# Centred feed-forward output rows in block 2, and the layer norms behind them without a mean

## The chip, the cores and the metric

The kernel runs on one core of one Trainium2 chip. The core has a matrix engine (TensorE, PE), and VectorE (DVE), ScalarE (ACT), GpSimd (POOL) and SyncE (SP, which here only issues DMAs). Each engine runs its own instruction stream in order, and the streams meet at semaphores. The metric is the device time of one execution in microseconds, as the median over runs; less is better.

## The reference, cut to what matters

A first block (two hybrid attention layers, not touched here) hands 256 tokens of width 1024 to a second block of two layers. Each of these is feed-forward, norm, attention mixer, norm, feed-forward, norm:

```python
D_MODEL, D_FF, DEPTH = 1024, 2816, 2
ALPHA = (2.0 * DEPTH) ** 0.25

def layer_norm(x, g, b):
    mu = jnp.mean(x, axis=-1, keepdims=True)
    var = jnp.mean(jnp.square(x - mu), axis=-1, keepdims=True)
    return (x - mu) * lax.rsqrt(var + LN_EPS) * g + b

def swiglu_2(x, w_in, w_out):
    h = x @ w_in
    gate, up = h[..., :D_FF], h[..., D_FF:]
    return (jax.nn.silu(gate) * up) @ w_out

for l in range(DEPTH):
    x = layer_norm(ALPHA * x + 0.5 * swiglu_2(x, ffn1_w_in[l], ffn1_w_out[l]), ln_g[l, 0], ln_b[l, 0])
    mix = hybrid_mixer(x, ...)
    x = layer_norm(ALPHA * x + mix, ln_g[l, 1], ln_b[l, 1])
    x = layer_norm(ALPHA * x + 0.5 * swiglu_2(x, ffn2_w_in[l], ffn2_w_out[l]), ln_g[l, 2], ln_b[l, 2])
```

The mean over the features of `x @ w_out` is `x` times the row means of `w_out`, so a `w_out` whose rows have mean zero gives a product whose mean is zero. The mean of `ALPHA * x` can be taken before the feed-forward ends.

## The kernel before

Activations lie transposed: the residual is `h`, 8 tiles of 128 features by 256 tokens, in fp32. A product in fp32 is made of three products of rounded halves, hi·hi, lo·hi and hi·lo, accumulated in PSUM.

**Weights.** They come as panels of 128 x 2048 fp32, one after another through three slots. SP loads a panel into `raw`; ACT copies it rounded into `whi` (`split_act`, L575); DVE (first 1280 columns) and POOL (the other 768) subtract `whi` from `raw` into `wlo` (`split_lo`, L584). PE waits for all three (`open_panel`). A slot of `raw` is loaded again when both subtractions are done, a slot of `whi` is written again when PE has used its panel. Each engine's program calls `step(p)`, which does its part of the split of the panel two ahead, in between its other work.

**A feed-forward (FFN)** of block 2 has 33 panels; there are four FFNs. With p0 as its first panel, p0 and p0+1 are hidden panels (gate and up of 128 hidden features), and then groups follow of two hidden panels and one output panel; p0+32 is a last output panel. The output panels p0+4, 7, ..., 31 and 32 are 11 per FFN, each 2 x 1024 columns: two tiles of 128 hidden rows by all 1024 outputs. The outputs accumulate in four PSUM banks over the whole FFN. `body` is a turn of six panels (two groups); turns run in a loop, whose code is the same for each turn. Block 1's FFNs have their last turn written out (`last=True`), which lets other work be put into it (`mids` on PE, a function between two of its panels).

**The start of an FFN.** Its input is a norm's output. The first six hidden panels don't wait for the norm: they run on raw operands (`xd`), and gate and up are scaled by the norm's 1/std behind PSUM (`gs`, `us`, L2716 and L2717). PE waits for `us` before it overwrites the bank. Meanwhile ACT and DVE make the normed operands `xh_n` (L1954) and `xl_n` (L2704), tile by tile, in between their steps of the split.

**The end of an FFN.** PE runs p0+32 output tile by output tile. DVE makes `u` = 2·ALPHA·h + PSUM (L3290) as tiles end; PE sums `u` over the features by products with a matrix of ones (`layer_means`, L1115); ACT copies the mean out of PSUM (L2306); DVE subtracts it from the eight tiles (L3182, or L3174 where a raw start follows); ACT squares (L642), PE sums the squares (L634), ACT takes the root (L647), DVE the reciprocal (L658). Behind ffn1 and behind the last FFN the norm is finished before anything else; behind ffn2 of layer 0 the next FFN starts raw (L2685 makes its operands) and PE fills its wait for them with ten products of zeros (L854). POOL adds the norm's bias to `h` (L3326).

Of the kernel before, what the change touches and what calls it, by code (L numbers as in the profile page):

```python
# [129 lines left out]
def program(nc, a, out, known):  # L130

    signals = {}
    with ExitStack() as stack:
# [38 lines left out]
        gate_ready, merged = sem("gate_ready"), sem("merged")  # L172

# [148 lines left out]
        tiny, o = at(o, "tiny", [P, 8])  # L322
        top = max(top, o)
# [209 lines left out]
        for l in range(L):  # L533
            base["ffn1", l] = ffn_panels(a["ffn1_w_in_2"][l], a["ffn1_w_out_2"][l])
            base["win2", l] = line(*[full(a["w_in_2"][l], 8, 256 * j, 256) for j in WIN2_ORDER])
            base["out2", l] = line(*[full(a["w_out_2"][l], 8, 256 * j, 256) for j in range(4)])
            base["ffn2", l] = ffn_panels(a["ffn2_w_in_2"][l], a["ffn2_w_out_2"][l], last=l == L - 1)
        N_PANELS = len(sizes)

# [26 lines left out]
        def split_act(act, p0, per=0, it=0, turns=1):  # L566
# [128 lines left out]
        def wait_raw(eng, tag, k):  # L695
# [3 lines left out]
            elif tag[0] == "norm2":  # L699
                eng.wait_ge(*dve_done.at((("out", tag[1]), "ev", k)))  # L700
            else:
                eng.wait_ge(*dve_done.at((tag, "d", k)))
# [122 lines left out]
        def _(pe):  # L825
# [181 lines left out]
            def ffn(tag, p0, t0, ops, last=False, fresh=None, evacuated=None, mids=None, tz=None, means=False):  # L1007
# [56 lines left out]
                def output(p, per, it, pair_end, step, s_, final=False):  # L1064
# [3 lines left out]
                    for j, n in ([(j, n) for n in range(8) for j in range(2)] if final else [(j, n) for j in range(2) for n in range(8)]):  # L1068
# [41 lines left out]
                output(p0 + 32, 0, 0, t0 + 22, 0, 0, final=True)  # L1110

# [504 lines left out]
            for l in range(L):  # L1616
                for which in (1, 2):
# [212 lines left out]
        def _(act):  # L1830
# [1731 lines left out]
```

## Time and profile before

| | |
|---|---|
| time, median of 3 runs | 2949.33 us (2944.74 to 2956.79) |
| profiled execution | 2939.85 us, span of its trace 2938.1 us |
| PE busy | 2798.4 us, 95% |
| DVE busy | 1466.6 us, 50% |
| ACT busy | 1251.1 us, 43% |
| POOL busy | 1086.8 us, 37% |
| read from HBM | 414.78 MB, mean 142 GB/s |

The busy time of an engine is an average over stages with different limits, so it does not say which engine a stage waits for; a timeline of that stage does. In a timeline a row is one instruction, or several alike (x8), with its start and its time; an end in square brackets is how long the engine stood idle before it and whose work released it. The four FFNs of block 2 start at about 1836, 2182, 2382 and 2728 us and end at about 2034, 2382, 2582 and 2938 us.

### The profile page before, as it was taken

The page shows a single profiled execution, that of the slowest core. Times are in us where ns is not written, and L with a number is a line of the kernel's source. Part 1 is how long each engine was busy: PE and PEld are TensorE (multiplying, and loading weights), DVE is VectorE, ACT ScalarE, POOL GpSimd, SP SyncE. Part 2 cuts the span into 40 slices and gives each one's busy share as a digit, 9 for nine tenths or more (in the row PEclk, how much of TensorE's full clock was granted, in tenths as well). Part 3 has the DMA queues.
Part 4 walks back from the last instruction along what each step waited for, and adds up shares of the span by engine and source line. Part 5 has one row for each costly group of instructions (what it writes and reads, how often), then busy time and mean ns, then how long its engine had stood idle before and what let it go on. Part 6 is the DMA issues. An engine that isn't in the chain of part 4 may idle for free. (4 is left out here: it accounts for less than half of the span.)

```text
span 2938.1 us, 53465 instructions
## 1 busy us (share of the span) xinstructions
PE 2798.4 (95%) x20983; PEld 2512.7 (86%) x20983; DVE 1466.6 (50%) x2543; ACT 1251.1 (43%) x1876; POOL 1086.8 (37%) x461
## 2 busy tenths in 40 slices
PE   7999999999999999999999999999889999988998
PEld 5667677788899999776889999998789999977998
DVE  3553543433633534655445655734756365366634
ACT  3321233433444544432355544544544454445543
POOL 0102020122355454211325354454526536533463
PEclk9999999999999999999999999999999999999999
DMA  6563343233466566311426666664326556632563
GB/s 220 169 210 99 115 128 96 68 96 107 131 197 187 175 186 178 93 46 44 98 65 181 179 201 185 180 194 143 115 77 187 181 155 197 193 101 60 157 200 101
DMA packets 574910, 418.12 MB, mean 142 GB/s; under 512 B 36694, under 2 KB 552476, under 8 KB 574748
## 3 DMA queue, kind: packets, MB, share of 16 engines
q1 hardware_dynamic: 574748, 415.88, 47.8%
q8 instruction: 112, 1.84, 0.3%
q14 instruction: 50, 0.41, 0.0%
HBM read 414.78 MB, written 2.88 MB: 142 GB/s over the span
## 5 line engine op out<-in xcount | busy, mean ns | idle before, releaser
L584 POOL TENSOR_TENSOR wlo<-raw,whi 128x768 fp32r<-128x768 f32 (+2 forms) x357 | 986.0, 2764 | 1613.0 <-ACT whi L575 1612.7
L584 DVE TENSOR_TENSOR wlo<-raw,whi 128x1280 fp32r<-128x1280 f32 (+2 forms) x357 | 540.0, 1513 | 535.6 <-ACT whi L575 534.7
L575 ACT ACTIVATE whi<-raw 128x2048 fp32r<-128x2048 f32 (+2 forms) x357 | 650.3, 1823 | 281.8 <-PE psum L1073 127.7
L607 PE MATMUL psum<-xh_n,whi 128*128 128x256 f32 (+3 forms) x2400 | 687.8, 287 | 18.5 <-DVE rtmp L3207 9.0
L608 PE MATMUL psum<-xl_n,whi 128*128 128x256 f32 (+3 forms) x2400 | 677.6, 282 | 0.0
L609 PE MATMUL psum<-xh_n,wlo 128*128 128x256 f32 (+3 forms) x2400 | 677.5, 282 | 0.0
L607 PEld LDWEIGHTS psum<-xh_n,whi 128*128 128x128 f32 (+2 forms) x2400 | 454.2, 189 | 39.1 <-issue 21.2
L609 PEld LDWEIGHTS psum<-xh_n,wlo 128*128 128x128 f32 (+2 forms) x2400 | 455.3, 190 | 3.1
L608 PEld LDWEIGHTS psum<-xl_n,whi 128*128 128x128 f32 (+2 forms) x2400 | 455.1, 190 | 2.9
L1071 PE MATMUL psum<-hidh,whi 128*128 128x256 f32 x1232 | 344.4, 280 | 0.7 <-DVE hidl L2738 0.7
L1073 PE MATMUL psum<-hidh,wlo 128*128 128x256 f32 x1232 | 342.7, 278 | 0.0
L1072 PE MATMUL psum<-hidl,whi 128*128 128x256 f32 x1232 | 342.7, 278 | 0.0
L1073 PEld LDWEIGHTS psum<-hidh,wlo 128*128 128x128 f32 x1232 | 232.7, 189 | 0.0
L1071 PEld LDWEIGHTS psum<-hidh,whi 128*128 128x128 f32 x1232 | 231.3, 188 | 1.2 <-issue 1.0
L1072 PEld LDWEIGHTS psum<-hidl,whi 128*128 128x128 f32 x1232 | 232.1, 188 | 0.2
L1969 ACT ACTIVATE sg<-psum 128x256 f32<-128x256 f32 x124 | 47.6, 384 | 331.6 <-PE psum L609 331.6
L607 PE MATMUL psum<-xh,whi 128*128 128x512 f32 (+2 forms) x424 | 156.7, 370 | 3.1 <-DVE xl L3092 3.1
L2734 DVE TENSOR_TENSOR hidf<-sg,psum 128x256 f32<-128x256 f32 x124 | 52.2, 421 | 205.1 <-ACT sg L1969 205.1
L608 PE MATMUL psum<-xl,whi 128*128 128x512 f32 (+2 forms) x424 | 152.9, 361 | 0.0
L609 PE MATMUL psum<-xh,wlo 128*128 128x512 f32 (+2 forms) x424 | 152.6, 360 | 0.0
L1018 PE MATMUL psum<-xd,whi 128*128 128x258 f32 (+1 forms) x480 | 144.2, 300 | 6.8 <-DVE us L2717 6.1
L1020 PE MATMUL psum<-xd,whi 128*128 128x258 f32 (+1 forms) x480 | 135.7, 283 | 0.0
(385 smaller groups left out, 5108.6 us busy)
## 6 DMA issues: line engine op xcount, KB each, us to landing
raw<-in_ffn_w_in SPq DMA_DIRECT2D x176, 512.0 KB
raw<-in_w_in SPq DMA_DIRECT2D x136, 512.0 KB
raw<-in_w_ffn_in SPq DMA_DIRECT2D x132, 512.0 KB
raw<-in_w_mod SPq DMA_DIRECT2D x96, 512.0 KB
raw<-in_ffn_w_out SPq DMA_DIRECT2D x88, 512.0 KB
raw<-in_w_ffn_out SPq DMA_DIRECT2D x66, 512.0 KB
raw<-in_w_out SPq DMA_DIRECT2D x40, 512.0 KB
raw<-in_w_a_o SPq DMA_DIRECT2D x16, 256.0 KB
```

The source lines that it names most:

```text
L575: act.activation(whi[slot][:, 0:size], raw[r % 3][:, 0:size], ACT.Copy).then_inc(hi_ready, 1)
L584: eng.tensor_tensor(wlo[slot][:, c0:c1], raw[raw_at[p0] % 3][:, c0:c1], whi[slot][:, c0:c1].bitcast(F32), ALU.subtract).then_inc(sem_, 1)
L607: pe.matmul(dst, sh, mh, start=start and n == 0, stop=False, skip_group_check=True)
L608: pe.matmul(dst, sh, ml, start=False, stop=False, skip_group_check=True)
L609: last = pe.matmul(dst, sl, mh, start=False, stop=n == len(pairs) - 1, skip_group_check=True)
L1018: pe.matmul(dst, w[0][:, k, :], xr_h, start=k == 0, stop=False, skip_group_check=True)
L1020: m = pe.matmul(dst, w[0][:, k, :], xr_l, start=False, stop=k == 7, skip_group_check=True)
L1071: pe.matmul(dst, hi[:, w0:w0 + P], hidh[:, s_, j, :], start=False, stop=False, skip_group_check=True)
L1072: pe.matmul(dst, hi[:, w0:w0 + P], hidl[:, s_, j, :], start=False, stop=False, skip_group_check=True)
L1073: m = pe.matmul(dst, lo[:, w0:w0 + P], hidh[:, s_, j, :], start=False, stop=False, skip_group_check=True)
L1969: act.activation(sg[:, c, :], bank[4 + c][:, 0:S], ACT.Silu).then_inc(silu_done, 1)
L2734: dve.tensor_tensor(hidf[:, c, :], sg[:, c, :], bank[4 + c][:, S:2 * S], ALU.mult).then_inc(hid_done, 1)
```

## The change

1. For the 44 output panels of block 2 (`centred`), ACT's one copy of 2048 columns becomes two of 1024, scaled by -1/1024 and with their sum over the row written to `row_mean`, a wait of ACT for itself, and two more passes of 1024 that write `whi` as the rounded weight plus `row_mean`. DVE's subtraction of 1280 columns becomes two of 1024, (raw + row_mean) - whi, which cover the whole panel. POOL's subtraction of 768 columns becomes one of 128 x 2 into an unused tile.
2. In the last turn, written out for all four FFNs now, POOL adds the eight tiles of `h` into one (`total`), PE multiplies it by ones (`residual_mean`), ACT copies the mean out of PSUM, and POOL subtracts it from the eight tiles. DVE's `u` waits for that (`centred`).
3. Behind the FFNs `layer_means`, ACT's copy of the mean, and DVE's eight subtractions are gone. Squares start on `u`; PE sums the first two tiles of squares within the last output panel. Behind ffn2 of layer 0 the raw operands are made from `u` within the last output panel, and the products of zeros are gone; POOL's bias there is added as before.

```diff
+        centred = [base[name, l] + j for l in range(L) for name in ("ffn1", "ffn2") for j in (*range(4, 32, 3), 32)]
...
+            if p0 in centred:
+                halves = [slice(0, D), slice(D, 2 * D)]
+                for j, c in enumerate(halves):
+                    m = act.activation(whi[slot][:, c], raw[r % 3][:, c], ACT.Copy, scale=-1.0 / D, accum_out=row_mean[:, slot, j:j + 1])
+                m.then_inc(rows_averaged, 1)
+                act.wait_ge(rows_averaged, it * (per // 3) + (centred.index(p0) + 1))
+                for j, c in enumerate(halves):
+                    m = act.activation(whi[slot][:, c], raw[r % 3][:, c], ACT.Identity, bias=row_mean[:, slot, j:j + 1])
+                m.then_inc(hi_ready, 1)
...
@@ split_dve, split_pool
+                dve.wait_ge(hi_ready, it * per + (p0 + 1))
+                for j in range(2):
+                    c = slice(D * j, D * j + D)
+                    m = dve.scalar_tensor_tensor(wlo[slot][:, c], raw[raw_at[p0] % 3][:, c], row_mean[:, slot, j:j + 1], whi[slot][:, c].bitcast(F32),
+                                                 ALU.add, ALU.subtract)
+                m.then_inc(lo_ready, 1)
...
+                pool.tensor_tensor(idle[:, 2 * (p0 % 3):2 * (p0 % 3) + 2], row_mean[:, p0 % 3, :], row_mean[:, p0 % 3, :], ALU.subtract).then_inc(lo_ready_pool, 1)
...
@@ PE's ffn
-                        if final and means and j == 1 and n in (3, 5):
-                            layer_means(tag, (n - 3, n - 2))
-                    if final and means:
-                        layer_means(tag, (4, 5, 6, 7))
+                        if final and squared and j == 1 and n == 5:
+                            pe_sum(pe, tag, 8, ln_bank(tag) + 1, slice(0, S), (0, 1))
+                    if final and squared:
+                        pe_sum(pe, tag, 8, ln_bank(tag) + 1, slice(0, S), range(2, 8))
...
+            def residual_mean(tg):
+
+                pe.wait_ge(*pool_done.at((tg, "total", 7)))
+                pe.matmul(bank[ln_bank(tg)][:, 0:S], ones[:], sq[:, 0, 0:S], start=True, stop=True).then_inc(*pe_done.tick((tg, "mean", 7)))
...
-                    if prev != "final":
+                    if prev[0] == "out2":
                         zero_products(1, 10)
-                    ffn(tg, base[tg], FT * site[0], (xh, xl, slice(0, S)), last=last, fresh=prev, tz=RAW * (site[0] - 2), means=True)
+                    ffn(tg, base[tg], FT * site[0], (xh, xl, slice(0, S)), last=True, fresh=prev, tz=RAW * (site[0] - 2),
+                        mids=lambda: residual_mean(tg), squared=which == 1 or last)
                     site[0] += 1
-                    if which == 1 or last:
-                        pe_sum(pe, tg, 8, ln_bank(tg) + 1, slice(0, S))
...
@@ ACT: a turn's extra work; layer_norm_act
+                if tag[0] != "ffn":
+                    return (None, None, lambda: layer_mean_act(tag), None)
...
-                layer_mean_act(tg)
                 act_squares(act, tg, [h[:, k, 0:S] for k in range(8)], slice(0, S), 1 if tg[0] == "out2" else 2, D, ln_bank(tg) + 1,
-                            lambda k: act.wait_ge(*dve_done.at((tg, "d", k))))
+                            lambda k: act.wait_ge(*dve_done.at((tg, "u", k))))
...
@@ DVE: layer_norm_dve, the end of an FFN
-                dve.wait_ge(*act_done.at((tg, "mean")))
-                for k in range(8):
-                    dve.tensor_tensor(h[:, k, 0:S], h[:, k, 0:S], rtmp[:, 0, :], ALU.subtract).then_inc(*dve_done.tick((tg, "d", k)))
...
-                    ffn(tg, base[tg], FT * site[0], last, RAW * (site[0] - 2), prev)
+                    ffn(tg, base[tg], FT * site[0], True, RAW * (site[0] - 2), prev)
                     site[0] += 1
-
-                    if prev != "final":
-                        dve.wait_ge(*pool_done.at((prev, "h", 7)))
+                    follows_raw = which == 2 and not last
+
                     for k in range(8):
                         accumulated(tg, k)
+                        dve.wait_ge(*pool_done.at((tg, "centred", k)))
                         dve.scalar_tensor_tensor(h[:, k, 0:S], h[:, k, 0:S], 2 * ALPHA, bank[k // 2][:, S * (k % 2):S * (k % 2) + S],
                                                  ALU.mult, ALU.add).then_inc(*dve_done.tick((tg, "u", k)))
+                        if follows_raw:
+                            raw_lo(tg, k - 1) if k else raw_bias_lo(tg)
+                    if follows_raw:
+                        raw_lo(tg, 7)
                     step(base[tg] + 32)
-                    if which == 1 or last:
+                    if not follows_raw:
                         layer_norm_dve(tg, last)
-                    else:
-                        layer_norm_raw(tg)
...
@@ POOL
+            def residual_total(tag, norm, ks):
+
+                for k in ks:
+                    if k == 1:
+                        if norm == "final":
+                            pool.wait_ge(*dve_done.at(((norm, "norm"), "lo", 7)))
+                        else:
+                            pool.wait_ge(*pool_done.at((norm, "h", 7)))
+                    else:
+                        pool.wait_ge(*pool_done.at((tag, "total", k - 1)))
+                    pool.tensor_tensor(sq[:, 0, 0:S], h[:, 0, 0:S] if k == 1 else sq[:, 0, 0:S], h[:, k, 0:S], ALU.add
+                                       ).then_inc(*pool_done.tick((tag, "total", k)))
+
+            def residual_centred(tag):
+
+                pool.wait_ge(*act_done.at((tag, "mean")))
+                for k in range(8):
+                    pool.tensor_tensor(h[:, k, 0:S], h[:, k, 0:S], rtmp[:, 0, :], ALU.subtract).then_inc(*pool_done.tick((tag, "centred", k)))
...
+                        if norm is not None and j in (0, 1):
+                            residual_total(tag, norm, (6, 7) if j else range(1, 6))
+                        if norm is not None and j == 4:
+                            residual_centred(tag)
                 step(p0 + 32)
```

ACT at the start of ffn1 of layer 1; `whi0_52` of the panel after `hidh` is p0+4, and then p0+7. Before:

```order
L1973 ACTIVATE sg_127<-gs_148,tiny_150 128x256
L1975 ACTIVATE hidh_128<-hidf_126 128x256
L575 ACTIVATE whi0_52<-raw0_49 128x2048
L1954 ACTIVATE xh_n_61<-h_58,par_63 128x256 x2
...
L1973 ACTIVATE sg_127<-gs_148,tiny_150 128x256
L1975 ACTIVATE hidh_128<-hidf_126 128x256
L575 ACTIVATE whi0_52<-raw0_49 128x2048
L1954 ACTIVATE xh_n_61<-h_58,par_63 128x256 x2
```

Now:

```order
L2011 ACTIVATE sg_127<-gs_148,tiny_150 128x256
L2013 ACTIVATE hidh_128<-hidf_126 128x256
L582 ACTIVATE whi0_52,row_mean_151<-raw0_49 128x1024 x2
L586 ACTIVATE whi0_52<-raw0_49,row_mean_151 128x1024 x2
L1992 ACTIVATE xh_n_61<-h_58,par_63 128x256 x2
...
L2011 ACTIVATE sg_127<-gs_148,tiny_150 128x256
L2013 ACTIVATE hidh_128<-hidf_126 128x256
L582 ACTIVATE whi0_52,row_mean_151<-raw0_49 128x1024 x2
L586 ACTIVATE whi0_52<-raw0_49,row_mean_151 128x1024 x2
L1992 ACTIVATE xh_n_61<-h_58,par_63 128x256 x2
```

Four passes of 1024 stand where one of 2048 stood, ahead of the same `xh_n`.

DVE at the end of ffn1 of layer 0, from the loop's end (L145) or the last turn to the reciprocal. Before:

```order
L584 TENSOR_TENSOR wlo1_56<-raw1_50,whi1_53 128x1280
L145 REGISTER_ALU
L145 COMPARE_AND_BRANCH
L3290 SCALAR_TENSOR_TENSOR h_58<-h_58,psum 128x256 x8
L584 TENSOR_TENSOR wlo2_57<-raw2_51,whi2_54 128x1280
L3182 TENSOR_TENSOR h_58<-h_58,rtmp_140 128x256 x8
L658 RECIPROCAL stat_73<-stat_73 128x256
```

Now:

```order
L609 SCALAR_TENSOR_TENSOR wlo2_57<-raw2_51,row_mean_151,whi2_54 128x1024 x2
L2772 TENSOR_TENSOR hidf_126<-sg_127,psum 128x256
L2776 TENSOR_TENSOR hidl_129<-hidf_126,hidh_128 128x256
L609 SCALAR_TENSOR_TENSOR wlo0_55<-raw0_49,row_mean_151,whi0_52 128x1024 x2
L2772 TENSOR_TENSOR hidf_126<-sg_127,psum 128x256
L2776 TENSOR_TENSOR hidl_129<-hidf_126,hidh_128 128x256
L598 TENSOR_TENSOR wlo1_56<-raw1_50,whi1_53 128x1280
L3325 SCALAR_TENSOR_TENSOR h_58<-h_58,psum 128x256 x8
L598 TENSOR_TENSOR wlo2_57<-raw2_51,whi2_54 128x1280
L688 RECIPROCAL stat_73<-stat_73 128x256
```

The loop's branch is gone from this place, a pair of 1024 columns stands for each output panel, and between the split and the reciprocal no subtraction of `rtmp` is left.

POOL at the same end. Before:

```order
L584 TENSOR_TENSOR wlo2_57<-raw2_51,whi2_54 128x768
L582 REGISTER_ALU
L584 TENSOR_TENSOR wlo0_55<-raw0_49,whi0_52 128x768
L582 REGISTER_ALU
L584 TENSOR_TENSOR wlo1_56<-raw1_50,whi1_53 128x768
L145 REGISTER_ALU
L145 COMPARE_AND_BRANCH
L584 TENSOR_TENSOR wlo2_57<-raw2_51,whi2_54 128x768
```

Now:

```order
L145 REGISTER_ALU
L145 COMPARE_AND_BRANCH
L620 TENSOR_TENSOR idle_152<-row_mean_151 128x2
L3376 TENSOR_TENSOR sq_74<-h_58 128x256
L3376 TENSOR_TENSOR sq_74<-sq_74,h_58 128x256 x4
L598 TENSOR_TENSOR wlo0_55<-raw0_49,whi0_52 128x768
L3376 TENSOR_TENSOR sq_74<-sq_74,h_58 128x256 x2
L598 TENSOR_TENSOR wlo1_56<-raw1_50,whi1_53 128x768
L620 TENSOR_TENSOR idle_152<-row_mean_151 128x2 x2
L3383 TENSOR_TENSOR h_58<-h_58,rtmp_140 128x256 x8
L598 TENSOR_TENSOR wlo1_56<-raw1_50,whi1_53 128x768
L598 TENSOR_TENSOR wlo2_57<-raw2_51,whi2_54 128x768
```

The seven sums of `h` stand among the splits of the last turn, and the eight subtractions stand ahead of the splits of the two panels that come after p0+32 (`wlo1_56`, `wlo2_57`).

## Rows read from the trace of the kernel before

**Rows 1.** The head and section 1 of the page.

```profile
span 2938.1 us, 53465 instructions
...
PE 2798.4 (95%) x20983; PEld 2512.7 (86%) x20983; DVE 1466.6 (50%) x2543; ACT 1251.1 (43%) x1876; POOL 1086.8 (37%) x461
```

**Rows 2.** Busy us of PE, PEld, DVE, ACT, POOL; then clock, DMA share, GB/s.

```profile
2440.00:2530.00 90.00, 90.00 (x797) 90.00 (x796) 37.17 (x42) 40.59 (x40) 53.91 (x18) 1.00 0.66 198
...
2383.00:2440.00 57.00, 55.97 (x463) 55.31 (x463) 44.00 (x67) 32.81 (x47) 28.37 (x17) 1.00 0.51 154
```

**Rows 3.** Timeline of PE, end of layer 0's ffn1 (start, us, engine, line).

```profile
2026.69 1.89 PE L1115 MATMUL psum<-h,ones 128*128 128x256 f32 x8
...
2029.97 3.72 PE L634 MATMUL psum<-sq,ones 128*128 128x256 f32 x16 [1.38 <-ACT sq L642]
```

**Rows 4.** Timeline of DVE, same stretch ([idle before <-releaser]).

```profile
2026.89 0.75 DVE L3290 SCALAR_TENSOR_TENSOR h<-h,psum 128x256 f32<-128x256 f32 x2 [1.53 <-PE psum L1073]
...
2027.56 1.49 DVE L584 TENSOR_TENSOR wlo<-raw,whi 128x1280 fp32r<-128x1280 f32 x1
```

**Rows 5.** Timeline of ACT, same stretch.

```profile
2029.50 2.98 ACT L642 ACTIVATE sq<-h 128x256 f32<-128x256 f32 x8 [0.49 <-DVE h L3182]
...
2032.49 1.28 ACT L647 ACT_TABLE_LOAD   x1
...
2033.79 0.47 ACT L647 ACTIVATE stat<-psum,eps 128x256 f32<-128x256 f32 x1
```

**Rows 6.** Timeline of PE, end of ffn2 of layer 0.

```profile
2378.29 1.89 PE L1115 MATMUL psum<-h,ones 128*128 128x256 f32 x8
...
2380.02 2.32 PE L854 MATMUL psum<-zero,ones 128*128 128x512 bf16 x10
...
2382.28 0.36 PE L1018 MATMUL psum<-xd,whi 128*128 128x258 f32 x1
```

**Rows 7.** Timeline of POOL, same stretch and the start behind.

```profile
2362.97 3.15 POOL L584 TENSOR_TENSOR wlo<-raw,whi 128x768 fp32r<-128x768 f32 x1 [3.68 <-ACT whi L575]
...
2368.63 3.15 POOL L584 TENSOR_TENSOR wlo<-raw,whi 128x768 fp32r<-128x768 f32 x1 [2.51 <-ACT whi L575]
...
2401.58 1.83 POOL L584 TENSOR_TENSOR wlo<-raw,whi 128x768 fp32r<-128x768 f32 x1 [4.08 <-ACT whi L575]
```

**Rows 8.** Timeline of ACT, start of ffn1 of layer 1.

```profile
2399.60 1.90 ACT L575 ACTIVATE whi<-raw 128x2048 fp32r<-128x2048 f32 x1
...
2401.40 0.89 ACT L1954 ACTIVATE xh_n<-h,par 128x256 fp32r<-128x256 f32 x2
...
2420.76 1.90 ACT L575 ACTIVATE whi<-raw 128x2048 fp32r<-128x2048 f32 x1
```

**Rows 9.** Timeline of DVE, same stretch.

```profile
2401.93 1.76 DVE L2704 SCALAR_TENSOR_TENSOR xl_n<-h,par,xh_n 128x256 fp32r<-128x256 f32 x1 [0.98 <-ACT xh_n L1954]
...
2404.02 0.41 DVE L2717 TENSOR_TENSOR us<-psum,stat 128x256 f32<-128x256 f32 x1
...
2423.09 2.41 DVE L2704 SCALAR_TENSOR_TENSOR xl_n<-h,par,xh_n 128x256 fp32r<-128x256 f32 x2 [0.59 <-ACT xh_n L1954]
...
2425.42 1.48 DVE L584 TENSOR_TENSOR wlo<-raw,whi 128x1280 fp32r<-128x1280 f32 x1
```

**Rows 10.** Timeline of PE, same stretch.

```profile
2404.57 0.36 PE L1018 MATMUL psum<-xd,whi 128*128 128x258 f32 x1 [1.03 <-DVE us L2717]
...
2427.51 0.28 PE L1071 MATMUL psum<-hidh,whi 128*128 128x256 f32 x1
```

**Rows 11.** Prices: timeline of ACT and of POOL, layer 0's mixer.

```profile
2061.87 0.19 ACT L1874 ACTIVATION_READ_ACCUMULATOR ap__141<-psum,ast 128x1 f32 x1
...
2061.96 0.28 ACT L1878 ACTIVATE ast<-sink,ast 128x1 f32<-128x1 f32 x1
...
2052.83 0.74 POOL L3412 TENSOR_TENSOR rc<-f,cos 128x256 f32<-128x256 f32 x1 [3.87 <-ACT f L2338]
```

**Rows 12.** All uses of line 3191 (ns: least, median, most).

```profile
L3191 DVE SCALAR_TENSOR_TENSOR xl_n<-h,par,xh_n x16: 478/480/486, 2037.1 to 2586.7; 128x256 fp32r<-128x256 f32 x16
```

More of the change, by code:

```diff
@@ L172, in program @@
         gate_ready, merged = sem("gate_ready"), sem("merged")
+        rows_averaged = sem("rows_averaged")
         place = [((nc.sbuf_base + 63) // 64) * 64]
@@ L322, in program @@
         tiny, o = at(o, "tiny", [P, 8])
+        row_mean, o = at(o, "row_mean", [P, 3, 2])
+        idle, o = at(o, "idle", [P, 8])
         top = max(top, o)
@@ L533, in program @@
         for l in range(L):
-            base["ffn1", l] = ffn_panels(a["ffn1_w_in_2"][l], a["ffn1_w_out_2"][l])
+            base["ffn1", l] = ffn_panels(a["ffn1_w_in_2"][l], a["ffn1_w_out_2"][l], last=True)
             base["win2", l] = line(*[full(a["w_in_2"][l], 8, 256 * j, 256) for j in WIN2_ORDER])
             base["out2", l] = line(*[full(a["w_out_2"][l], 8, 256 * j, 256) for j in range(4)])
-            base["ffn2", l] = ffn_panels(a["ffn2_w_in_2"][l], a["ffn2_w_out_2"][l], last=l == L - 1)
+            base["ffn2", l] = ffn_panels(a["ffn2_w_in_2"][l], a["ffn2_w_out_2"][l], last=True)
         N_PANELS = len(sizes)
+        centred = [base[name, l] + j for l in range(L) for name in ("ffn1", "ffn2") for j in (*range(4, 32, 3), 32)]
         def load_raw(sp, parts, r, per, it):
@@ L587, in split_dve @@
         def split_dve(dve, p0, per=0, it=0, turns=1):
+            if p0 in centred:
+                in_range(p0, per, turns)
+                slot = p0 % 3
+                dve.wait_ge(hi_ready, it * per + (p0 + 1))
[4 more added lines that the diff above has]
+                m.then_inc(lo_ready, 1)
+                return
             split_lo(dve, lo_ready, lambda n: (0, dve_cols(n)), p0, per, it, turns)
         def split_pool(pool, p0, per=0, it=0, turns=1):
+            if p0 in centred:
+                in_range(p0, per, turns)
+                pool.wait_ge(hi_ready, it * per + (p0 + 1))
+                pool.tensor_tensor(idle[:, 2 * (p0 % 3):2 * (p0 % 3) + 2], row_mean[:, p0 % 3, :], row_mean[:, p0 % 3, :], ALU.subtract).then_inc(lo_ready_pool, 1)
+                return
             split_lo(pool, lo_ready_pool, lambda n: (dve_cols(n), n), p0, per, it, turns)
@@ L700, in wait_raw @@
                 eng.wait_ge(*dve_done.at((("out", tag[1]), "ev", k)))
+            elif tag[0] == "ffn2":
+                eng.wait_ge(*dve_done.at((tag, "u", k)))
             else:
@@ L1005, in clear_banks, with ffn @@
                     pe.matmul(bank[b][:, 0:32], ones_b, zero[:], start=True, stop=True)
-            def ffn(tag, p0, t0, ops, last=False, fresh=None, evacuated=None, mids=None, tz=None, means=False):
+            def ffn(tag, p0, t0, ops, last=False, fresh=None, evacuated=None, mids=None, tz=None, squared=False):
                 fh, fl, cols = ops
@@ L3331, in ffn @@
                     step(p0 + j)
-                    if norm is not None:
+                    if norm is not None and norm != "final":
                         layer_norm_pool(norm, (2 * j - 8, 2 * j - 7) if j >= 4 else ())
@@ L3399, in _ @@
                 end("pool", ("ffn", l))
-            prev = None
+            prev = "final"
             for l in range(L):
@@ L3431, in _ @@
                     tg = ("ffn%d" % which, l)
-                    ffn(tg, base[tg], last=which == 2 and l == L - 1, norm=prev)
+                    ffn(tg, base[tg], last=True, norm=prev)
                     end("pool", tg)
```

6 lines of the change are left out of this document (4 added, 2 removed).

## The prediction, made before the changed kernel ran

> **What bounds the kernel now.** The page's first section is read first: PE is busy for 2798.4 of 2938.1 us [rows 1], so what the change does to the other engines counts only where PE waits for them. Busy time by stretch comes next. In the middle of an FFN PE is busy for 90.00 of 90 us at full clock, with ACT at 40.59, DVE at 37.17 and POOL at 53.91 [rows 2]: nothing that the others gain or lose there moves the end while they keep ahead. In the 57 us in which an FFN starts PE is busy for 55.97, and DVE for 44.00 [rows 2]: little slack, and the place to look for a loss. Last come the timelines of an FFN's end, where PE waits for the chain of the norm, and of its start.
>
> So the sum has three terms: the ends (a gain), the starts (a loss), and the middles. It is made on the profiled execution (2939.85 us, its span 2938.1), which lies 0.3% below the median of 2949.33; the difference that it gives is put on the median.
>
> **Prices.** A copy of 2048 columns on ACT takes 1.90 us and the next instruction starts 1.80 after it [rows 8]. Eight squares of 256 columns take 2.98 [rows 5], 0.37 each. The line through 1.80 and 0.37 gives about 0.95 for 1024 columns. Reading a row sum out is an instruction of 0.19, with the next 0.09 after its start [rows 11]. A centred split is four passes (3.8), two such reads (0.2 to 0.4), a wait for ACT's own semaphore and two bias operands, for which the trace has no row. I take 0.4 for these together; a wait for another engine's semaphore is 0.49 in rows 5, which bounds the first from above, and zero bounds both from below. That makes 4.5 us (4.0 to 5.2), 2.6 more than before.
>
> DVE: one subtraction of 1280 columns takes 1.49 [rows 4]. The new form has two fp32 tensors in SBUF and a scalar per partition, as line 3191 has, and that takes 480 ns for 256 columns at the median [rows 12]. At the slope of about 1.05 ns a column, between 1280 columns (1.49) and the 0.41 of 256 in rows 9, 1024 columns take 1.25 and the pair about 2.45: 1.0 more. From four times 480 ns a half it would be 1.9, and the pair 3.8; that is the upper bound.
>
> POOL loses a subtraction that takes 1.83 alone and 3.15 where DVE's runs beside it [rows 7]. In PE's clock nothing changes: the middle runs at 1.00 [rows 2].
>
> **The ends.** At the end of layer 0's ffn1 the last means start at 2026.69 and take 1.89, the squares' sums start at 2029.97, and the root (0.47) at 2033.79, so the norm's std is there at 2034.26 [rows 3, 5]. Now PE's last output ends at about the same time: four products of the mean within it (0.24 each by rows 3) are replaced by four of squares, and one product of the residual's mean is added before. DVE's last two `u` end at 2027.64 [rows 4]. ACT's last square then ends near 2028.2, the table load behind it (1.28, rows 5) ends near 2029.5 to 2029.8, and the root near 2030.0 to 2030.3. PE's other sums of squares start at 2026.7, go at 0.23 each [rows 3] and end before the load does, so the load is what is late next. The gain is 4.0 (3.4 to 4.3). Three ends have this form (both ffn1, and the last FFN): 12.0.
>
> Behind ffn2 of layer 0 the means start at 2378.29 and the products of zeros at 2380.02; the raw operands' first product is at 2382.28 [rows 6]. Without means the operand is ready soon after `u`; the earliest is 2377.7, a gain of 4.6. But POOL's parts of the next FFN's first panels now stand behind the eight subtractions from `h`. POOL's part of p0+32 started at 2362.97, that of the next p0 at 2368.63 [rows 7]. Now ACT has two centred splits in a row (p0+31 and p0+32, 2.6 longer each) and the copy of the mean, which makes p0+32 up to 5.2 later, near 2368. Eight subtractions at 0.74, by a row of the same shape [rows 11], are 5.9, one hold by DVE as long as POOL's own 1.83, and the part of 3.15 behind them ends near 2379.2, some 1.5 to 1.7 after PE is ready. I take 2.9 (1.7 to 4.6). The ends together gain 14.9 (12 to 17.5).
>
> **The starts.** At the start of layer 1's ffn1 ACT splits p0+4 at 2399.60, and `xh_n` at 2401.40 follows it [rows 8]. DVE's `xl_n` at 2401.93 takes 1.76 where such an instruction takes 0.48 [rows 9, 12], since POOL's subtraction started at 2401.58 and runs for 1.83 [rows 7]; then `us` at 2404.02, and PE's product at 2404.57, which had waited for 1.03 [rows 10]. Now ACT's split ends 2.6 later, so `xh_n` does too, but POOL no longer holds DVE: `xl_n` is ready at 2404.5 + 0.5, `us` ends near 2405.75, and PE goes on at about 2405.9, 1.3 later. DVE's pair behind it is 1.0 longer, so its queue is 2.3 late. The next output panel, p0+7, is split at 2420.76 [rows 8]; 2.3 later and with 4.5 its `whi` is ready at 2427.55. One `xh_n` (0.45), two `xl_n` (0.4 each, no longer held to 2.41 as in rows 9) and the pair (2.45) follow, to 2431.3. PE wanted it at 2427.51 [rows 10], and DVE's part was ready at 2426.90 then [rows 9], so the slack was 0.6. The start is 3.9 late by this, which holds the 1.3; p0+10 may add 0.3. Behind it ACT and DVE have more than half their time free [rows 2] and get ahead again. I take 4.2 (3.3 to 6), and not below nothing, since work is added to both queues that PE waits for. All four starts have the same order of splits and operands; I take them as equal: 16.8 (13 to 24).
>
> **The middles.** ACT's split costs 2.6 more in every group of three panels, and DVE's 1.0. PE's 90 us hold some 5.5 such groups (48 products for each of three panels), so ACT goes from 40.59 to 55 and DVE from 37.17 to 43 [rows 2]: hidden, price nothing. `raw` slots come free up to 3.6 later, while the queues stand at a share of 0.66 [rows 2]; if DMA fell behind there, PE would show waits in each group, and 0.3 in each of some 40 would make 12 us. In the last turn POOL's sums (seven of 0.74) replace subtractions of 1.83 to 3.15 each; PE's product of the mean may wait up to 0.9 for them, which stands in the range.
>
> **Sum:** -14.9 + 16.8 + 0 = +1.9, by which the profiled execution would take 2941.7. On the median of 2949.3 that is 2951, the forecast.
>
> **Rivals.**
>
> *The starts stay hidden.* PE waited there for only 1.03 [rows 10], and the engines were idle for a quarter of the stretch [rows 2]. If the split of p0+7 can be done in these gaps, only the ends remain: 2949.3 - 14.9 = 2934. For it speaks that `xl_n` is no longer held twice (1.76 and 2.41 for 0.48 and 0.88). Against it: `whi` of p0+7 stands in ACT's queue behind a product's `hidh`, and with 4.5 it can't be there before PE wants it.
>
> *POOL's subtraction of the next hidden panel slips between DVE's two halves.* POOL has nothing to do at an output panel now and reaches p0+5 and p0+8 early; its 1.83 can begin between the halves, as it did ahead of `xl_n` in rows 7 and 9, and DVE waits it out. That adds up to 1.8 to each start (7.2), and by the same lock some 1.5 to each of three ends (4.5): 2951 + 11.7, about 2963. It decides where ACT's next `whi` is ready less than 2.45 after the output panel's. For it: rows 9 show two instructions so held. Against it: ACT's next split takes 1.8, with two `xh_n` ahead of it.
>
> *The new DVE form runs at half rate.* Then a half takes some 2.3 and the pair 4.5, 2.05 more than in the sum, twice in a row at each start (p0+4, p0+7): 4.1 x 4 = 16.4, or 2967. Line 3191 at 480 ns for 256 columns, against 410 to 420 ns for a plain form, speaks against it [rows 9, 12]. The Trainium skill (Vector Engine (DVE) Microarchitecture Reference, Points that are easy to get wrong) says that this form, with two sources in SBUF that aren't bf16, runs at half throughput. By that rule the pair would cost twice the plain rate and the time would be that of this rival; the row of 480 ns, the same form with the same kinds of source, doesn't agree.
>
> **How the numbers follow.** Forecast 0.58, starts hidden 0.17, POOL between the halves 0.18, half rate 0.07. A difference under 0.5% (14.7 us, so between 2934.6 and 2964.1) is about what a measurement of this kernel can't tell from none. The forecast's own range is 2944 to 2962 (the ends' 12 to 17.5 against the starts' 13 to 24). Faster by more: most of the hidden starts (0.10) and 0.03 of the forecast. Slower: half of POOL's case (0.09), most of the half rate (0.05), 0.05 of the forecast by DMA or by later starts. The range, 2932 to 2968, leaves out the outer parts of the rivals.
>
> **What would show it.** In the new trace: the gap between the std of an FFN's end and its last `u` (6.6 before, about 2.5 now); PE's wait for `us` at a start and for the split of p0+7 (1.03 and none before; 2.3 and some 2.6 now); ACT's centred split at 4.5; DVE's halves at 1.25; middles at 100% of PE. The forecast is wrong if p0+7's split is ready before PE asks for it, if a half takes over 1.8, or if PE waits in the middle of an FFN.

## The result and the profile after

Over 20 runs each, the changed kernel takes 2961.43 us at the median (2940.25 to 2974.38), the kernel before 2945.57 (2927.48 to 2956.79). The ratio is 1.0052, 95% interval 1.0033 to 1.0070: slower by 10 to 21 us. The forecast was +1.9, with 2951 for the time; 2961 lies within the stated range, and the ratio at the edge (0.5%) between what was called no change and what was called slower.

The head and section 1 of the changed kernel's page answer to [rows 1]:

```profile
span 2959.9 us, 53445 instructions
...
PE 2805.8 (95%) x20917; PEld 2521.0 (85%) x20917; DVE 1504.6 (51%) x2555; ACT 1358.8 (46%) x2096; POOL 1027.9 (35%) x521
```

ACT is busy for 108 us more and POOL for 59 less, and that says nothing of the end. The four FFNs do, cut at the same places of PE's timeline in both traces. "Start" is from the first raw product to the first hidden panel on normed operands (p0+8, behind p0+7), "end" from the output panel p0+28 to what follows the norm (behind ffn2 of layer 0: to the next raw product), and "middle" is between them. In us, before and after:

| FFN | start | middle | a group of three panels | end |
|---|---|---|---|---|
| layer 0, ffn1 | 50.26, 55.73 | 108.80, 113.07 | 16.32, 16.96 | 40.12, 36.28 |
| layer 0, ffn2 | 51.07, 57.96 | 113.07, 113.07 | 16.96, 16.96 | 33.99, 29.90 |
| layer 1, ffn1 | 50.69, 58.04 | 108.79, 108.79 | 16.32, 16.32 | 40.12, 36.17 |
| layer 1, ffn2 | 50.69, 57.80 | 108.80, 108.80 | 16.32, 16.32 | 39.51, 35.65 |
| sum of differences | +26.8 | +4.3 | | -15.7 |

Starts and ends together make +11.1, which is what the change does. The rest of the 21.8 us between the two spans is the middle of one FFN at another pace (+4.3; this is taken up with the last experiment) and 6.4 us in block 1 and the mixers, which the change leaves alone. Experiment 7 shows how far two executions of one kernel lie apart by themselves.

The first start loses less (5.5) than the other three (6.9 to 7.4). It follows block 1, and PE waited there for `us` for 1.97 before; now that wait is 3.06.

**An end.** PE, ACT and DVE of the changed kernel at the end of layer 0's ffn1, where [rows 3 to 5] showed the kernel before:

```profile
2037.53 1.02 PE L664 MATMUL psum<-sq,ones 128*128 128x256 f32 x4
...
2039.81 2.75 PE L664 MATMUL psum<-sq,ones 128*128 128x256 f32 x12
```

```profile
2040.50 0.85 ACT L672 ACTIVATE sq<-h 128x256 f32<-128x256 f32 x2 [1.43 <-DVE h L3325]
2041.37 1.28 ACT L677 ACT_TABLE_LOAD   x1
2042.66 0.47 ACT L677 ACTIVATE stat<-psum,eps 128x256 f32<-128x256 f32 x1
```

```profile
2040.01 0.75 DVE L3325 SCALAR_TENSOR_TENSOR h<-h,psum 128x256 f32<-128x256 f32 x2 [1.53 <-PE psum L1105]
2040.67 2.11 DVE L598 TENSOR_TENSOR wlo<-raw,whi 128x1280 fp32r<-128x1280 f32 x1
```

The last `u` ends at 2040.76, the std at 2043.13: 2.4 us, where it was 6.6 in the rows before. As forecast, the table load behind the last squares is late next, but narrowly: it ends at 2042.65, and PE's sums at 2042.56.

**A start.** ACT, DVE, POOL and PE of the changed kernel at the start of layer 1's ffn1, which answer to [rows 7 to 10]; the new raw start is 14.23 later than the old one (2396.51 for 2382.28):

```profile
2437.34 1.04 ACT L582 ACTIVATE whi<-raw 128x1024 fp32r<-128x1024 f32 x1
2438.29 0.19 ACT L582 ACTIVATION_READ_ACCUMULATOR whi<-raw 128x1 f32 x1
2438.39 1.05 ACT L582 ACTIVATE whi<-raw 128x1024 fp32r<-128x1024 f32 x1
2439.34 0.18 ACT L582 ACTIVATION_READ_ACCUMULATOR whi<-raw 128x1 f32 x1
2439.55 2.19 ACT L586 ACTIVATE whi<-raw,row_mean 128x1024 fp32r<-128x1024 f32 x2
2441.65 0.89 ACT L1992 ACTIVATE xh_n<-h,par 128x256 fp32r<-128x256 f32 x2
2442.45 1.90 ACT L589 ACTIVATE whi<-raw 128x2048 fp32r<-128x2048 f32 x1
```

```profile
2419.91 2.47 DVE L609 SCALAR_TENSOR_TENSOR wlo<-raw,row_mean,whi 128x1024 fp32r<-128x1024 f32 x2
...
2442.18 0.96 DVE L2742 SCALAR_TENSOR_TENSOR xl_n<-h,par,xh_n 128x256 fp32r<-128x256 f32 x2 [3.09 <-ACT xh_n L1992]
2443.06 4.25 DVE L609 SCALAR_TENSOR_TENSOR wlo<-raw,row_mean,whi 128x1024 fp32r<-128x1024 f32 x2
```

```profile
2444.43 1.80 POOL L598 TENSOR_TENSOR wlo<-raw,whi 128x768 fp32r<-128x768 f32 x1 [0.50 <-ACT whi L589]
```

```profile
2396.51 0.36 PE L1050 MATMUL psum<-xd,whi 128*128 128x258 f32 x1 [1.21 <-POOL wlo L598]
...
2420.14 0.46 PE L1050 MATMUL psum<-xd,whi 128*128 128x258 f32 x1 [2.25 <-DVE us L2755]
...
2447.41 0.43 PE L1103 MATMUL psum<-hidh,whi 128*128 128x256 f32 x1 [2.70 <-issue]
...
2454.55 0.28 PE L637 MATMUL psum<-xh_n,whi 128*128 128x256 f32 x1
```

ACT's centred split takes 4.4 us, DVE's pair 2.47: both as forecast. But at p0+7 the pair takes 4.25. All uses of DVE's line 609 in this kernel, and the two of this pair (ns: least, median, most), show where:

```profile
L609 DVE SCALAR_TENSOR_TENSOR wlo<-raw,row_mean,whi x88: 1271/1312/2830, 1865.2 to 2934.5; 128x1024 fp32r<-128x1024 f32 x88
...
L609 DVE SCALAR_TENSOR_TENSOR wlo<-raw,row_mean,whi x2: 1497/2163/2829, 2443.1 to 2444.5; 128x1024 fp32r<-128x1024 f32 x2
```

POOL starts p0+8's 1.80 us subtraction at 2444.43, DVE's second half starts behind it at 2444.49 and takes 2.83 instead of some 1.3. Of the 88 halves three take over 1.8, those at p0+7 of the last three FFNs. At the first start POOL comes later, when the second half is already running, and it is POOL that is held (2.69 for 1.80); DVE and POOL there:

```profile
1887.49 2.47 DVE L609 SCALAR_TENSOR_TENSOR wlo<-raw,row_mean,whi 128x1024 fp32r<-128x1024 f32 x2
```

```profile
1888.97 2.69 POOL L598 TENSOR_TENSOR wlo<-raw,whi 128x768 fp32r<-128x768 f32 x1 [2.22 <-ACT whi L589]
```

Back at layer 1's ffn1, PE waits for p0+7 until 2447.41 (the row names no releaser; DVE's pair ends at 2447.31), and then its 48 products take 7.14 us, where they took 5.46 in the kernel before. The windows of the changed kernel behind the wait for `us`, over the wait for p0+7 and behind it, and of a middle (columns as in [rows 2]), show why:

```profile
2420.00:2424.00 4.00, 3.86 (x19) 3.89 (x20) 3.52 (x5) 1.39 (x3) 0.00 (x0) 0.57 0.15 20
...
2445.00:2447.40 2.40, 0.00 (x0) 0.02 (x1) 2.40 (x3) 0.00 (x0) 2.40 (x2) 1.00 0.00 0
2447.40:2451.00 3.60, 3.58 (x17) 3.60 (x18) 3.12 (x7) 1.42 (x3) 2.83 (x2) 0.53 0.61 196
2451.00:2454.50 3.50, 3.50 (x33) 3.50 (x32) 2.85 (x5) 1.71 (x2) 2.10 (x1) 1.00 1.05 332
...
2470.00:2560.00 90.00, 90.00 (x797) 90.00 (x796) 41.53 (x43) 52.83 (x67) 38.29 (x19) 1.00 0.68 199
```

The granted clock behind the wait is 0.53, near the lower of its two levels (1.2 GHz of 2.4): 17 products in 3.6 us instead of some 32. That is 1.7 us. It fell behind the wait for `us` too (0.57, 19 products in 4 us), which makes PE come to p0+7 some 1.6 later than it would at full clock, and so wait for it that much less. The middle is as full of PE's work as before, with ACT's 52.83 for 40.59 and DVE's 41.53 for 37.17 beside it.

### The profile page after: what moved, and what is told of

It is laid out like the page before. It is cut to its first block and busy times, and to the rows that moved or that the text cites. A ratio compares the mean times of both kernels' runs of the same rounds, so it can differ in the third digit from the quotient of the medians.

```text
span 2959.9 us, 53445 instructions
## 1 busy us (share of the span) xinstructions
PE 2805.8 (95%) x20917; PEld 2521.0 (85%) x20917; DVE 1504.6 (51%) x2555; ACT 1358.8 (46%) x2096; POOL 1027.9 (35%) x521
## 5 line engine op out<-in xcount | busy, mean ns | idle before, releaser
L598 POOL TENSOR_TENSOR wlo<-raw,whi 128x768 fp32r<-128x768 f32 (+2 forms) x313 | 844.3, 2701 | 1516.9 <-ACT whi L589 1516.6
L598 DVE TENSOR_TENSOR wlo<-raw,whi 128x1280 fp32r<-128x1280 f32 (+2 forms) x313 | 478.0, 1528 | 438.1 <-ACT whi L589 437.3
L589 ACT ACTIVATE whi<-raw 128x2048 fp32r<-128x2048 f32 (+2 forms) x313 | 565.7, 1809 | 207.6 <-PE psum L639 78.6
L609 DVE SCALAR_TENSOR_TENSOR wlo<-raw,row_mean,whi 128x1024 fp32r<-128x1024 f32 x88 | 119.3, 1394 | 176.0 <-ACT whi L586 176.0
L1050 PE MATMUL psum<-xd,whi 128*128 128x258 f32 (+1 forms) x480 | 146.7, 306 | 12.8 <-DVE us L2755 10.8
L2013 ACT ACTIVATE hidh<-hidf 128x256 fp32r<-128x256 f32 x154 | 64.4, 418 | 193.5 <-DVE hidf L2772 124.1
```

The source lines that it names most:

```text
L598: eng.tensor_tensor(wlo[slot][:, c0:c1], raw[raw_at[p0] % 3][:, c0:c1], whi[slot][:, c0:c1].bitcast(F32), ALU.subtract).then_inc(sem_, 1)
L609: m = dve.scalar_tensor_tensor(wlo[slot][:, c], raw[raw_at[p0] % 3][:, c], row_mean[:, slot, j:j + 1], whi[slot][:, c].bitcast(F32), ALU.a ...
L1050: pe.matmul(dst, w[0][:, k, :], xr_h, start=k == 0, stop=False, skip_group_check=True)
L2013: act.activation(hidh[:, s_, c, :], hidf[:, c, :], ACT.Copy).then_inc(hid_hi, 1)
```

## The experiments

Theory A: the loss stands at the starts and has three parts, the longer splits in ACT's and DVE's queues, POOL's hold on DVE's second half, and the clock's fall behind PE's wait; the ends gain as forecast. The rivals put the loss into the middles (B), into the ends (C), or hold that the three parts are not what they seem (D to F). Each FFN's start is read from PE's timeline as above; where a mean is given, it is over the last three FFNs, which start alike (50.8 in the kernel before, 57.9 in the changed one).

**1. The first two output panels are split plainly.**

```diff
-for j in (*range(4, 32, 3), 32)]
+for j in (*range(10, 32, 3), 32)]
```

> The changed kernel with output panels p0+4 and p0+7 of each feed-forward split in the old way (their rows are not centred, so a small part of the mean stays in). Theory A: the loss stands at the starts only (about 7.3 us each: the longer splits in ACT's and DVE's queues 3.8, POOL's subtraction of p0+8 holding DVE's second half 1.8, and the clock's fall behind PE's wait 1.7), the ends gain about 3.9 each. Then PE has no wait ahead of p0+7, its wait for the scaled up half is back at about 1.0, and the time is 16 us under before, ratio 0.9947. Rival B: the starts cost little and the loss comes from the middles, where the splits are longer (slots free later, a slower pace of PE): then this kernel is at most 3 us faster than the changed one, ratio 1.004.

Starts: 50.06, 50.69, 50.68, 50.75, the same as before to 0.2. Ends: 36.9, 29.9, 36.2, 35.9. The wait for the scaled up half is back at 1.02:

```profile
2413.44 0.36 PE L1050 MATMUL psum<-xd,whi 128*128 128x258 f32 x1 [1.02 <-DVE us L2755]
```

The time: ratio 0.9972 (0.9945 to 0.9998), a gain of 8 us; 0.9947 (16 us) was expected and is just within the interval. For B the ratio should have been near 1.004. The loss of the starts comes from 8 of the 44 centred panels. The other 36 cost at most 1.1 us an FFN (middles of 109.4, 113.4, 109.9 and 113.4 for 108.8 and 113.1 at the two paces), most of it just behind the start. B falls.

**2. Centred splits with the old ends.** The kernel before, with the three edits of the split in it and the last turn written out, and no other.

> The kernel before with the centred splits in all 44 panels and the last turn written out, but with the old ends (means, subtractions and products of zeros as before). Theory A: all of the loss and none of the gain, 4 starts of about 7.3 us less what the first start loses less, 27 us, ratio 1.009; ends as long as before. Rival C (the ends are where the changed kernel loses, POOL's and PE's waits in the last turn): this kernel is within 5 us of before.

Ratio 1.0098 (1.0066 to 1.0131), starts 54.40, 58.97, 59.06, 58.90, ends 41.1, 33.5, 40.5, 39.5. The split alone costs this, and the old ends stay as long as they were (to 1.0); C falls. In the last three starts PE's wait ahead of p0+7 is longer than in the changed kernel, and the one for `us` (2.25) cost no clock. PE's row, and the window behind the wait for `us` at this start:

```profile
2459.22 0.55 PE L1101 MATMUL psum<-hidh,whi 128*128 128x256 f32 x1 [4.21 <-issue]
```

```profile
2432.00:2436.00 4.00, 4.00 (x34) 4.00 (x34) 3.52 (x6) 1.40 (x3) 0.00 (x0) 1.00 0.17 20
```

Still p0+7 starts 50.8 us after the raw start, as in the changed kernel (50.9). So the time of p0+7 is set by ACT and DVE, and what PE loses ahead of it, in the wait for `us` and in any fall of the clock there, is covered by its wait for p0+7.

**3. POOL waits for DVE's pair.**

```diff
 for j in range(8):
+    if norm is not None and j in (3, 6):
+        pool.wait_ge(lo_ready, p0 + j + 2)
     step(p0 + j)
```

> The changed kernel with two waits on POOL at each start: its subtractions of p0+5 and p0+8 begin only when DVE's part of p0+4 and p0+7 is done. Theory A: DVE's pair at p0+7 takes 2.47 instead of 4.25, PE's wait ahead of p0+7 falls from 2.7 to about 0.9, 1.8 per start or 7 us in all; and if a wait of 0.9 leaves the clock up (the wait of 1.03 in the kernel before did), 1.7 more per start, 14 us in all, which is the ratio 1.000. Rival D (POOL's hold is only the last of several waits, and what comes behind it was late too): the wait ahead of p0+7 stays over 2 us and the time moves by less than 3 us.

DVE and POOL of this kernel at the same place, and a window over the first 2.1 us of PE's panel p0+7:

```profile
2426.15 2.69 DVE L609 SCALAR_TENSOR_TENSOR wlo<-raw,row_mean,whi 128x1024 fp32r<-128x1024 f32 x2
```

```profile
2428.92 1.84 POOL L598 TENSOR_TENSOR wlo<-raw,whi 128x768 fp32r<-128x768 f32 x1 [1.90 <-DVE wlo L609]
```

```profile
2428.94 0.36 PE L1103 MATMUL psum<-hidh,whi 128*128 128x256 f32 x1 [1.14 <-issue]
```

```profile
2428.90:2431.00 2.10, 2.06 (x17) 2.09 (x18) 2.10 (x4) 0.51 (x1) 2.08 (x2) 1.00 0.48 103
```

The pair takes 2.69, PE waits 1.14 instead of 2.70, the clock stays at 1.00, and the last three starts take 55.0 to 55.1: 2.9 less than in the changed kernel, of the 3.5 expected; the first, which has no hold, takes 54.5 for 55.7. D falls. The pair is 1.6 shorter without POOL's hold; the other 0.2 over 2.47 is in its first half and stays. The time: 1.0031 (1.0009 to 1.0054), where 1.000 had been worked out with the clock's part and 1.003 without. The traces show why it is not 1.000 although the clock stayed up: the middles take 0.8 to 1.0 longer in each FFN (109.6 to 109.8 for 108.8 at this pace), so of the 9.8 us that the four starts gain some 6 are left.

**4. Products of zeros in PE's wait.**

```diff
 hidden(1, p + 4, per, it, t + 3, step)
+if filled:     # the first turn only
+    for _ in range(16):
+        pe.matmul(bank[0], ones_b, zeros, start=False, stop=False, skip_group_check=True)
```

> The changed kernel with 16 products of zeros (about 3.6 us, added to an accumulator, so they change nothing) on PE ahead of the output panel p0+7 of each start. Theory A (the fall of the granted clock behind the wait is a cost of its own): p0+7 starts when it did, but its 48 products take 5.45 instead of 7.1 us, 1.7 per start, 7 us less than the changed kernel, ratio 1.003. Rival E (the slow products come from something else that happens there, such as the load of the slots or DVE's and POOL's traffic): p0+7 still takes about 7.1 and the time does not fall.

PE and the window of p0+7, at the start of layer 1's ffn1:

```profile
2447.28 3.63 PE L1125 MATMUL psum<-zero,ones 128*128 128x512 bf16 x16
...
2450.55 0.47 PE L1103 MATMUL psum<-hidh,whi 128*128 128x256 f32 x1
```

```profile
2450.20:2455.80 5.60, 5.60 (x49) 5.34 (x47) 4.46 (x9) 3.13 (x4) 3.43 (x3) 1.00 0.81 260
```

The clock stays at 1.00 and p0+7 takes 5.5 to 5.7 us instead of 7.0 to 7.2, with much the same traffic beside it (a DMA share of 0.81, for 0.61 and 1.05 over the two parts of the panel in the changed kernel): E falls. The starts take 56.3 to 57.0: the last three 1.3 less at the mean, the first 0.5 more. In the time this can't be seen (1.0052, 1.0028 to 1.0076; the changed kernel has the same ratio): the 3.5 us that remain are under what these runs resolve.

**5. One of the two panels alone.** Centred at p0+7 alone of the two (p0+4 plain), and at p0+4 alone (p0+7 plain), one run each, so their traces count and not their times:

> The changed kernel with p0+4 alone split in the old way in each feed-forward (its rows are not centred), p0+7 centred. Theory A: the wait for the scaled up half is 1.0 as before; p0+7's split begins as early as before, takes 2.5 more on ACT and 1.0 more on DVE, up to 1.8 more where POOL holds DVE, less the 1.45 that POOL no longer takes from the low halves, against a slack of 0.6: PE waits 1.5 to 3.2 ahead of p0+7, and a start takes 52.2 to 55.5. Rival: p0+7's split costs nothing by itself, and the start takes 50.7.

> The changed kernel with p0+7 alone split in the old way in each feed-forward (its rows are not centred), p0+4 centred. Theory A: the wait for the scaled up half is 2.25 as in the changed kernel; the queue is 2.36 late at p0+7, against a slack of 0.6, so p0+7 starts 1.8 later than before, of which 1.2 is the wait for the scaled up half (and what the clock may lose behind it), and a start takes 52.4 to 53. Rival: the lateness of p0+4 is made good by then, and the start takes at most 51.9 (50.7 and the 1.2).

With p0+4 plain the wait for `us` is 1.03, that ahead of p0+7 3.16 to 3.25, and the start 55.8 to 56.0, over the 52.2 to 55.5 expected by the fall of the clock that I had left out there (p0+7 takes 7.1 to 7.3). PE at p0+7 of layer 1's ffn1, with p0+4 plain:

```profile
2444.31 0.55 PE L1103 MATMUL psum<-hidh,whi 128*128 128x256 f32 x1 [3.16 <-issue]
```

With p0+7 plain the start is 52.6, 53.4 and 52.6, where 52.4 to 53 was expected; the clock fell behind the wait for `us` in the second of these alone (0.57). So p0+7's own split costs 5.0 with its hold and clock, and p0+4's lateness handed on 2.0; together they make the 7.1.

**6. Another order on DVE.** If the loss is lateness in a chain, it goes when the chain is cut. DVE made `gs` and `us` only behind `xl_n`, which waits for `xh_n`, which stands behind ACT's split. They need only PE's product and the norm's `stat`:

```diff
 normed(norm, 1)
-normed_lo(norm, 0)
 hidden(1, p0 + 1, 0, 0, t0 + 1, 0, 0, 1, lambda: step(p0 + 2))
+normed_lo(norm, 0)
 normed_lo(norm, 1)
...
-normed_lo(norm, 6)
-normed_lo(norm, 7)
 step(p0 + 5)
+normed_lo(norm, 6)
+normed_lo(norm, 7)
```

(2 and 4 are moved as 0 is.)

> The changed kernel with DVE's order at the starts changed: the scaled gate and up of a hidden panel no longer stand behind the low halves of the normed operands, which wait for ACT's split and its high halves, and at p0+7 the split's pair stands ahead of the low halves 6 and 7. Theory A (the loss is lateness handed on along the chain of ACT's split, the high halves, the low halves, the scaled gate and ACT's silu): a link of the chain is then no longer than 5 to 6.6 us, p0+7's split is ready before PE asks for it, neither the wait for the scaled up half nor that ahead of p0+7 is left, and the start takes 49.7 to 50.7 us where the changed kernel takes 57.9 and the kernel before 50.7. With the ends' gain of 15.7 that is 16 to 20 us under before, ratio 0.994. Rival F (the panel's data or the free slot is what ACT waits for, not its own queue): the wait ahead of p0+7 stays at 2 us or more and the time is that of the changed kernel, 1.004.

Ratio 0.9942 (0.9914 to 0.9970): 2929.24 us against 2947.36. The starts take 49.8 each, and neither wait is left in the last three (in the first 0.67 is left ahead of p0+7). DVE's scaling and pair, and PE, at the start of layer 1's ffn1 (raw start 2382.49):

```profile
2401.59 0.41 DVE L2755 TENSOR_TENSOR us<-psum,stat 128x256 f32<-128x256 f32 x1
2404.36 2.51 DVE L609 SCALAR_TENSOR_TENSOR wlo<-raw,row_mean,whi 128x1024 fp32r<-128x1024 f32 x2 [2.36 <-ACT whi L586]
...
2424.17 2.48 DVE L609 SCALAR_TENSOR_TENSOR wlo<-raw,row_mean,whi 128x1024 fp32r<-128x1024 f32 x2 [2.30 <-ACT whi L586]
```

```profile
2444.84 0.36 PE L1103 MATMUL psum<-hidh,whi 128*128 128x256 f32 x1 [1.51 <-DVE wlo L609]
```

`us` is made 2.8 ahead of the split's pair instead of behind it, p0+7's pair ends at 2426.65 and PE takes the panel at 2426.76 without a wait; F falls. Something of the lateness is left: in the last three FFNs PE waits some 1.5 for p0+10, which I had not expected, and the middles take 1.3 to 1.7 more than the 113.1 of their pace. Of the kernels here it has the lowest ratio, though its interval overlaps that of experiment 1, and it keeps all of the change. The two moves (the scaling, and p0+7's pair ahead of the last low halves) were not run apart. Nor was the new order run on the kernel before: the starts are 0.5 to 1.3 shorter here than there, so some 3.6 of the gain may be had without the change.

**7. Both kernels profiled once more.**

> The kernel before, unchanged, profiled once more. In the traces so far the middle of a feed-forward goes at 16.3 to 16.4 us a group of three panels in some and at 17.0 in others (layer 0's ffn2 in the kernel before, layer 0's both in the changed one), with PE busy throughout. Theory G (this pace is a matter of the execution and not of the change): the starts (50.3 to 51.1) and ends (40.1, 34.0, 40.1, 39.5) come out the same to 0.5, and the four paces come out in another pattern. Rival: the pace belongs to the program, and layer 0's ffn2 alone is at 17.0 again.

> The changed kernel, unchanged, profiled once more. Theory G: starts (55.7 for the first, 57.8 to 58.0) and ends (36.3, 29.9, 36.2, 35.7) the same to 0.6, and another pattern of paces than 17.0, 17.0, 16.3, 16.3. Rival: the same pattern again, so that the change slows the middles of layer 0 by 4 to 5 us each.

One run each. The kernel before: groups of 16.96, 16.96, 16.32, 16.32 (16.32, 16.96, 16.32, 16.32 the first time), starts 52.4, 51.2, 50.7, 50.8, ends 41.0, 34.0, 40.1, 39.5. The changed one: 16.96, 16.32, 16.32, 16.32 (16.96 twice, 16.32 twice the first time), starts 54.2, 58.9, 59.1, 58.1, ends 36.3, 29.8, 36.2, 36.3. The pace of a middle is thus not the program's, as theory G has it, and the ends lose nothing of their gain.

It had been expected that the starts come out the same too, to 0.5 or 0.6; not all did. The first of the kernel before takes 2.2 more (and its end 0.9), and there the clock fell behind the wait for `us`, where it had stayed up the first time. The windows behind this wait, the first time and now:

```profile
1861.56:1865.16 3.60, 3.60 (x31) 3.60 (x32) 3.12 (x6) 1.98 (x2) 0.00 (x0) 1.00 0.28 91
```

```profile
1857.95:1861.55 3.60, 3.60 (x17) 3.60 (x18) 3.12 (x6) 1.98 (x2) 0.00 (x0) 0.53 0.36 98
```

In the changed kernel the first start is 1.5 shorter and the others 0.3 to 1.1 longer, again with the clock. At the second and third it stayed up behind the wait for `us`, PE came to p0+7 earlier and waited 4.2 for it, and p0+7 then took 8.0 and 8.2; at the first the wait ahead of p0+7 was 1.02 and the clock stayed up behind it. So a single start is known to some 1 to 2 us from one trace.

## Why the prediction was right or wrong

- *PE sets the end, only starts and ends count, the middles cost nothing.* Right: the groups take 16.32 or 16.96 in both kernels, and the first experiment leaves 36 centred panels in place at a loss of at most 1.1 an FFN, which is little and not nothing.
- *The ends gain 14.9.* Right: 15.7. The three with a norm gained 3.84, 3.95 and 3.86 for 4.0, and the step named as late next (the table load) is it. Behind ffn2 of layer 0 the gain is 4.1 for 2.9: POOL's parts of the next FFN's panels are behind its subtractions, but PE waits 1.21 for them, less than the 1.5 to 1.7 counted, and without that wait it would have gained 5.3, where 4.6 was counted.
- *Prices.* Right: a centred split 4.4 for 4.5, a pair 2.47 for 2.45. The half-rate rival is out: the Trainium skill (Vector Engine (DVE) Microarchitecture Reference, Points that are easy to get wrong) says that this form, with two sources in SBUF that aren't bf16, runs at half throughput; 2.47 us for two halves of 1024 columns, where the plain form takes 1.49 for 1280, doesn't agree.
- *The starts lose 16.8.* This term was mis-sized: 26.8. What it counted came out. The wait for `us` is 2.25 in the last three starts (2.3 forecast), the chain is 2.4 late at p0+7's split (2.3), and with POOL's hold taken away (experiment 3) p0+7 starts 3.9 to 4.1 later than before in each of the four (3.9 forecast; 2427.51 to 2431.3 is 3.8). That is 16.0 of the 26.8. Two parts were missing. First, POOL's subtraction slips in ahead of DVE's second half; experiment 3 puts this at 4.2 in all. It was a rival at 0.18, priced at 1.8 in each of four starts; it came in three, at 1.6. It was held to be unlikely because ACT's next split needs 1.8 with two `xh_n` ahead of it. But the prediction's own chain has DVE's pair behind an `xh_n` and two `xl_n`, 1.25 after `whi`, and the rival's condition was reckoned from `whi`, as if the pair began there. In the trace the pair began 1.3 after its `whi`, and p0+8's `whi` came 1.3 after that, within the first half. The rival's other part, a hold of 1.5 at the ends, did not happen. Second, the clock was put at nothing, by the row of a middle (1.00), and the wait ahead of p0+7 was priced as a wait alone. The panel behind it takes 1.5 to 1.8 longer, 6.6 in all, nearly all of it the lower clock (experiment 4).
- *The signs.* PE's wait ahead of p0+7 was forecast at 2.6 and is 2.7, and that is luck: POOL's hold of 1.6 is in it, and PE came to it some 1.5 late by the fall of its clock behind the wait for `us`. Without the hold it is 1.1 to 1.3 (experiment 3), and with the clock up behind the wait for `us` it is 4.2 (experiments 2 and 7). One of the three signs of being wrong came: a half takes over 1.8 (2.83, at p0+7 in three FFNs), held by POOL and not slow by itself.
- *The net.* +11 by the traces and 10 to 21 by the runs, where +1.9 was forecast: two terms of about 15 each stood against each other, so 10 us in one of them is all of the difference that the traces show. The measured 2961 is at the upper end of the forecast's own 2944 to 2962, and nearest to the 2963 of the rival with POOL between the halves. That nearness is luck as well: of its 11.7 some 4.2 came, and the clock, which no rival had, made up most of the rest.

The Trainium skill (SBUF — State Buffer, Who interferes with whom) says that a DVE instruction with two SBUF inputs contends with a GpSimd instruction that reads SBUF, and that issue order decides who blocks. The trace agrees: DVE's pair takes 4.25 us with POOL's start ahead of its second half, 2.47 to 2.69 with POOL behind; and at the first start, where the second half came first, POOL's subtraction takes 2.69 for 1.80.

## What to carry to other kernels

Here work added to helper engines that are half idle on average cost little where the bounding engine is fed from a stock (at most 1.1 us for nine panels), and most of its length where several engines hand one result round in a chain: look for that stretch and price the edit there. When the sum is a difference of two like terms, a wait needs its second price as well, which is what the bounding engine does in the microseconds behind it. Where a step becomes two instructions, ask what another engine can start between them. And before a longer step is given up, look whether the instructions queued behind it really need it: putting two of them ahead was worth more here than the change had lost.

## What was not expected of the hardware

TensorE's granted clock over the 3.6 us behind a wait of PE, in all the traces of FFN starts here: behind waits of 0.6 to 1.66 us it stayed at 1.00. Behind 1.76 to 1.97 it was 0.53 and 0.65 in two cases and 1.00 in three; behind 2.24 to 2.26 it was 0.53 to 0.70 in nine cases and 1.00 in nine; behind 2.69 to 3.25 it was 0.53 to 0.70 in twelve cases and 1.00 in one. Behind 4.16 to 4.22 it was 0.50 in all five, with p0+7 taking 8.0 to 8.3 us. With products of zeros in the wait it stayed at 1.00. What decides between two waits of one length is not shown.

The middles of the FFNs go at one of two paces, 16.32 or 16.96 us for three panels (from p0+13 on, in every trace), with PE busy throughout and the granted clock at 1.00 in both. Which one an FFN gets changes from execution to execution of the same kernel, and FFNs of one execution differ. It is worth 4.3 us in an FFN's middle, as much as the change's gain at an end. What decides it stays open: the runs are from several chips, and none was made for it.
